# Normalising the first attention's heads inside the second attention instead of behind it

## The edit

`head_norm` and `s_diff` leave the list behind `mla` and become stages beside groups 1 to 11 of `mla`; the first three parts of `n_mo`, which lay beside its groups before too, get other places. Entry k of the new list goes to `mla.beside[k + 1]`. No operation is added or dropped in the source.

```diff
         n_mo.total = g(2)
-        for k in (0, 1, 2):
-            mla.beside[4 * k + 5].append(On(scalar=n_mo.part(k).scalar))
-            mla.beside[4 * k + 6].append(On(vector=n_mo.part(k).vector))
-        fl += [mla] + head_norm.steps() + [s_diff.one(k) for k in range(4)] + [n_mo.part(3), n_mo.root(), n_mo.spread()]
+        at_group = [[head_norm.square(0)], [head_norm.sum(0), head_norm.square(1)],
+                    [head_norm.sum(1), head_norm.square(2)], [head_norm.sum(2), head_norm.square(3)],
+                    [head_norm.sum(3), n_mo.part(0)], [head_norm.roots()], [head_norm.spread(0)],
+                    [head_norm.spread(1), s_diff.one(0)], [head_norm.spread(2), s_diff.one(1), n_mo.part(1)],
+                    [head_norm.spread(3), s_diff.one(2)], [s_diff.one(3)], [], [n_mo.part(2)], [], []]
+        for k, stages in enumerate(at_group):
+            mla.beside[k + 1] += stages
+        fl += [mla, n_mo.part(3), n_mo.root(), n_mo.spread()]
```

## The computation

```python
a = attn_map(qb1, k1) - lam * attn_map(qb2, k2)
o = jnp.einsum('bhqk,bhkd->bhqd', a.astype(v.dtype), v, preferred_element_type=jnp.float32)
o = o * lax.rsqrt(jnp.mean(o * o, axis=-1, keepdims=True) + RMS_EPS) * gain    # per head, 8 heads of 64
...
mla_out = _rms_norm(_latent_attention(q_m, k_m, v_m), mla_out_g[l])            # over all 512 features
x = x + jnp.concatenate([diff_out, mla_out], axis=-1) @ w_out[l]
```

## The kernel as it stood

| | |
|---|---|
| time, median of 3 (us) | 2185.11 (2182.98 to 2187.15) |
| profiled execution, its own time (us) | 2187.15 |
| its span in the profile (us) | 2185.3 |
| PE busy (us) | 1977.7 (90%) |
| weight loads of PE, beside it (us) | 1533.9 (70%) |
| DVE busy (us) | 1090.0 (50%) |
| ACT busy (us) | 790.8 (36%) |
| chain that ended last | PE 75%, DVE 10%, DMA 8%, ACT 4%, issue 2% |

### Profiler output for the unedited kernel

The page is one execution under the profiler, slowest core; times in us unless marked ns, Lnnn a source line. Parts: engine busy times, 40 slices in busy tenths (PEclk is TensorE's granted clock), DMA queues, the critical chain, the costliest instruction groups (busy, mean ns, idle before and its releaser), DMA issues.

```text
span 2185.3 us, 25690 instructions
## 1 busy us (share of the span) xinstructions
PE 1977.7 (90%) x9978; PEld 1533.9 (70%) x9978; DVE 1090.0 (50%) x1998; ACT 790.8 (36%) x1651; POOL 120.9 (6%) x85
## 2 busy tenths in 40 slices
PE   6899869885987778999898999999998999999997
PEld 4665438764654447778887888888876768888886
DVE  6667536454211116885555543644555644434444
ACT  4345544451211115644444322222332643222222
POOL 0000000000000006211321000000000000000000
PEclk8899889996998986999999999999998999999999
DMA  5101403325999983112001233232321012322321
GB/s 174 41 12 52 135 3 109 130 93 216 412 411 411 396 345 106 58 68 68 30 1 34 87 97 105 74 110 93 100 88 39 1 58 97 97 97 87 106 88 47
DMA packets 78393, 261.08 MB, mean 119 GB/s; under 512 B 9377, under 2 KB 11681, under 8 KB 77889
## 3 DMA queue, kind: packets, MB, share of 16 engines
q1 hardware_dynamic: 68112, 231.47, 29.6%
q0 software_dynamic: 5040, 19.58, 2.8%
q10 hardware_dynamic: 5120, 8.39, 1.1%
HBM read 242.62 MB, written 16.79 MB: 119 GB/s over the span
## 4 chain that ended last, share of the span: by engine, by line
PE 75%; DVE 10%; DMA 8%; ACT 4%; issue 2%; POOL 0%; ACTq 0%; DVEq 0%; SPq 0%; POOLq 0%
PE ps_pair L279 18%; PE ps_pair L280 17%; PE ps_pair L281 17%; DMA split_acts_as_f<-w_experts 6%; PE ps_pair L874 4%; PE ps_pair L1857 3%; PE ps_out L902 3%; PE ps_turn L2365 2%; PE ps_turn L886 2%; PE ps_pair L2365 1%; ACT g L938 1%; PE ps_shared L902 1%; DVE w_low L240 1%; ACT w_high L234 1%; DMA w_raw<-w_mem 1%
## 5 line engine op out<-in xcount | busy, mean ns | idle before, releaser
L279 PE MATMUL ps_pair<-split_acts,w_high 128*128 128x512 f32 (+1 forms) x1816 | 721.8, 397 | 25.6 <-DVE split_acts L608 10.6
L281 PE MATMUL ps_pair<-split_acts,w_low 128*128 128x512 f32 (+1 forms) x1816 | 708.9, 390 | 0.0
L280 PE MATMUL ps_pair<-split_acts,w_high 128*128 128x512 f32 (+1 forms) x1800 | 702.8, 390 | 0.0
L240 DVE TENSOR_TENSOR w_low<-w_raw,w_high 128x1024 fp32r<-128x1024 f32 (+5 forms) x257 | 291.9, 1136 | 300.5 <-ACT w_high L234 298.6
L279 PEld LDWEIGHTS ps_pair<-split_acts,w_high 128*128 128x128 f32 x1816 | 346.4, 191 | 105.8 <-issue 23.9
L281 PEld LDWEIGHTS ps_pair<-split_acts,w_low 128*128 128x128 f32 x1816 | 346.0, 191 | 72.7
L280 PEld LDWEIGHTS ps_pair<-split_acts,w_high 128*128 128x128 f32 x1800 | 344.3, 191 | 67.1 <-issue 0.2
L234 ACT ACTIVATE w_high<-w_raw 128x1024 fp32r<-128x1024 f32 (+5 forms) x257 | 251.2, 978 | 193.7 <-PE ps_pair L281 172.7
L1857 PE MATMUL ps_pair<-split_acts_as_f 128*64 128x256 f32 x512 | 133.8, 421 | 37.1 <-DMA split_acts_as_f<-w_experts 32.8
L1859 PE MATMUL ps_pair<-split_acts_as_f 128*64 128x256 f32 x512 | 134.2, 422 | 0.0
L1857 PEld LDWEIGHTS ps_pair<-split_acts_as_f 128*64 128x64 f32 x512 | 75.1, 152 | 75.6 <-issue 48.6
(11 more groups left out here) (480 smaller groups left out, 2297.6 us busy)
## 6 DMA issues: line engine op xcount, KB each, us to landing
split_acts_as_f<-w_experts SPq DMA_DIRECT2D x192, 512.0 KB, 13.4
w_raw<-w_gu SPq DMA_DIRECT2D x88, 512.0 KB, 3.4
w_raw<-w_down SPq DMA_DIRECT2D x32, 448.0 KB, 3.3
w_raw<-w_gdnin SPq DMA_DIRECT2D x26, 512.0 KB, 3.5
w_raw<-w_out SPq DMA_DIRECT2D x24, 512.0 KB, 3.5
rows_y<-scratch ACTq DMA_DIRECT2D x64, 128.0 KB, 6.3
w_raw<-w_down SPq DMA_DIRECT2D x16, 512.0 KB, 3.4
w_raw<-w_in SPq DMA_DIRECT2D x15, 512.0 KB, 4.0
```

The source lines that it names most:

```text
L240: dve.tensor_tensor(WL[:, t % SPLIT, 0:kt * m], WRAW[:, t % RING, 0:kt * m], WH[:, t % SPLIT, 0:kt * m].bitcast(F32), ALU.subtract).then_i ...
L279: pe.matmul(out, wh[:, k, :], self.high(k), start=(k == 0), stop=False)
L280: pe.matmul(out, wh[:, k, :], self.low(k), start=False, stop=False)
L281: last = pe.matmul(out, wl[:, k, :], self.high(k), start=False, stop=(k == self.kt - 1))
```

## Measured

Slower: a run takes 0.66% more time than it did.

| | before | after |
|---|---|---|
| time, median (us) | 2185.26 | 2199.80 (2197.80 to 2200.98) |
| ratio to before, 95% interval | | 1.0066 [1.0048, 1.0084] |
| profiled execution, its own time (us) | 2187.15 | 2205.47 |
| its span (us) | 2185.3 | 2203.6 |
| PE busy in the span (us) | 1977.7 | 1990.8 |

The kernel became slower by about 14.5 us, or 0.66%. The profiled execution of the changed kernel was longer than its median by 5.7 us, so its span of 2203.6 us overstates the loss; the stretch that the change touches is read by itself.

The account below looks back on a forecast made before the run. Engines were taken to work serially behind the attention, and PE to have little idle time inside it (busy 53.56 of 62.00 us). Saving 21.5, adding 20 of delays and 2 for the clock gave about +0.5: 2186 us, range 2177 to 2193.

Parts of the forecast that it names:

- The saving behind the attention: Between the attention's last output copy and the latent norm's addition: only the last square remains, so about 21.5 us leave.
- The root: In group 6: table load, root and reciprocal delay group 7's probabilities; transposes about 9 us apart, 6.5 us more.
- Spreads, gains and splits: In groups 7 to 10: DVE's spread wait, gain and split subtraction precede the maxima PE needs; about 3 us each, 12 in all.
- the clock: In the attention: long idle time may let the clock fall, as it did behind the attention, for perhaps 2 us more.
- The sums: Inside the attention: the head norm's sums and the last split together add some 1.5 us.

## Looking back

### Why the prediction was wrong

The prediction was 2186 us with a range up to 2193 us: 21.5 us saved behind the attention, 20 us of delays put into it, 2 us for a lower clock. The kernel took 2199.8 us, 14.5 us more than before. Below, "the stretch" runs from the first scores of the latent attention to the start of the product `out`; in the traces it took 87.6 us before the change and 99.2 after it, 11.6 us more.

**The main cause.** The change lets DVE, within one group of the attention, wait for a half that ACT or PE computes in that same group, while PE waits for DVE. These waits leave PE idle (6.70 us at the root alone), the granted clock of the attention falls from 0.94 to 0.78, and PE's products then lengthen the very waits. With the same operations placed so that no half waits for the other in its own group, the kernel took 2175.6 us, 9.6 us less than before the change; that the placement makes the loss is thus shown. With all waits left as the change has them and products of constants put into PE's pauses, so that the clock was 0.94 again, the stretch took 92.5 us: the fallen clock carries about 6.7 of the 11.6 us, and the waits, set against what is saved behind the attention, the other 4.9. Timed, that kernel took 2188.3 us, 11.4 us less than the changed one by the ratios to the kernel before; the intervals leave 5 to 18 us, and what goes beyond 6.7 lies outside the stretch and is not shown to come from this clock. The two are not independent, since it is the waits that bring the clock down.

**The saving behind the attention: right, a little small.** The prediction said that only the last square would lie between the last copy and the norm's addition, and took 21.5 us. The time from the last values to the product `out` fell from 27.91 to 4.72 us, that is 23.2 us; the 1.7 us more are the latent norm's products for its sum and its spread, which took 1.02 and 1.16 us at the high clock, instead of 1.84 and 2.08.

**The root: right.** It was put at 6.5 us in group 6, for the table load, the root and the reciprocal. PE's transposes of groups 6 and 7 start 8.44 us apart instead of 2.28, that is 6.2 us. The prediction counted one table load, and the trace has two more than before: one for the exponentials behind the root (at 276.48, 1.28 us) and one for the latent norm's root (at 333.03, 1.28 us). Neither shows up as a cost: the first is not on the chain that ended last, and the second was done 0.6 us before the sums that its root needs. The Trainium skill gives the load about 1283 ns (ScalarE: Activation LUTs, section What ACT_TABLE_LOAD costs), as this trace does (1.28 us); it adds a drain of about 1.38 us to each switch, and here the root starts 0.01 us behind the end of the load and the load 0.02 us behind the copy ahead of it, so no such time is seen.

**Spreads, gains and splits: the right waits, too small.** The prediction said that DVE would wait for a spread and then do its gain and a split before the maxima that PE needs, and took 3 us for each of four groups. From PE's transposes of group 7 to those of group 12 it was 18.7 us, not 12. With the clock held high the same interval was 14.1 us longer than before, so about 2 us of the miss are the waits and 4.6 us the clock; as the added products themselves held PE up a little there, the share of the waits is if anything smaller.

**The step that failed: the clock.** The prediction named a fall of the clock and priced it at 2 us, as an item added at the end. In the stretch it cost about 6.7 us (99.22 us, against 92.50 with the clock held up). It is not the whole miss: in the stretch +0.5 us was predicted and +11.6 measured. Of these 11.1 us the clock makes 4.7. The other 6.4 us remain with the clock held high: 4.9 for the latent norm's parts and 1.4 for the sums, both below, and 2.1 for the spreads, gains and splits, less about 2 us by which the root, the last values and the work behind the attention came out better than their terms. The trace of the kernel before showed what to expect of the clock: behind the attention, where the engines work one after the other, the granted clock was 0.67, and the change brings that same way of working into a stretch that ran at 0.94. Every product of PE there, 51.2 us of them before the change, stood to be slowed, not only the added ones. The Trainium skill (TensorE: Matmul & The Clock Gate, section HAM oscillation — how this bites in real kernels) describes short bursts of products that start at the lower clock again after each wait, and the traces agree: eight transposes took 1.97 us behind a pause of 6.70 us, and 1.09 us where added products had filled the pause.

**A step that was missing, and failed too: the parts of the latent norm.** The diff also moves their addition on DVE into the group in which ACT computes the square, and the prediction left this out. It put at nothing what shows, against the kernel before, as 2.1 us from PE's transposes of group 5 to those of group 6 and 2.8 us from those of group 13 to those of group 14. Yet with the parts put back alone the kernel took 2197.6 us, no clear difference: the two intervals shrank by 4.7 us, and as much came back in the others, 3.0 us of it where products with the values now ran at the lower clock. A wait taken away gave nothing while others kept the clock down.

**The sums: half of their price.** The prediction put the sums over features and the last split at 1.5 us. The four sums alone cost 3.0 us, as one takes 1.02 us on PE, which had no idle time for it there.

What stays open: of the 14.5 us, 11.6 are seen in the stretch. About 1.9 more are seen in the products right behind it (119.75 us instead of 117.89 up to the next attention's first values), and the rest cannot be assigned, since single executions differ by several us behind the stretch whatever the attention does: from the first to the last addition to `x` it was 1845.8 us in the changed kernel and 1845.5 in the one with the halves apart, which is the fastest of all, against 1837.1 before. And even with the halves apart the attention takes 14.7 us more than before (74.4 us against 59.7), with a granted clock of 0.86; what of that could still be had is not shown.

### What to carry to other kernels

When work is slipped between the stages of a pipeline of engines that each run in order, put the two halves of every hand-off into different stages: the same operations gave 2175.6 us with the halves apart and 2197.6 us with them together. Where the stage is bound by TensorE, price a pause not by its length alone but also by what the following products lose at the lower clock, and look whether the work that is moved ran at a low clock in its old place, as this did at 0.67, and takes its waits along. Removing one wait of several may show nothing while others keep the clock down, as the 2197.6 us against 2199.8 did here.

### What the hardware showed that was not expected

Products that do nothing useful made the kernel faster: 17 of them (0.87 us each), most of them in pauses that the waits leave anyway, took the changed kernel from 2199.8 to 2188.3 us (by the ratios to the kernel before 1.0066 and 1.0014). They have to fit: with 34 of them, which overran the pauses, it took 2201.5 us. And a float32 product of 128x512 took 0.87 to 1.02 us on PE at the high clock, in two records of the trace; whoever takes one record for one product halves its price, as the expectation of the 34 products did.
